# Attention mask by TensorE, transposed U by ScalarE alone, and the own chunks' scan states moved from GpSimd to VectorE, in a two-block hybrid layer on eight cores

## The chip, the cores and the metric

One Trainium2 chip; the program runs on 8 cores, each of which computes 128 of the 1024 positions of the output and exchanges nothing with the others. The metric is the device time in microseconds (us) of the slowest core.

## The reference, cut to what matters

Two layers follow each other. The change touches the first one only, and there two branches that both start from the normalised input `h`: a sliding-window attention and a state-space scan.

```python
# attention: blocks of queries against a window of 128 keys before them
logits = einsum(q, k) * HEAD_DIM ** -0.5
mask   = band_ok & (key_pos >= 0)
logits = where(mask, logits + bias, NEG_INF)
m      = maximum(max(logits), sink)            # per query and head
p      = exp(logits - m)
denom  = sum(p) + exp(sink - m)
out    = (p / denom) @ v
# state-space branch: 32 groups of 16 channels, 64 complex states each
bu = u @ b_bar                                  # real and imaginary
h[t] = a * h[t-1] + bu[t]                       # associative scan over t
y  = re(h) @ c_re - im(h) @ c_im + d_skip * u
```

After them come gates, a merge, an MLP of 4096 hidden units and a second layer with three branches. They are the larger part of the time and are not touched.

## The kernel before, in words

Each core handles its 128 positions and 16 before them (144 in all). The bass program writes out each engine's instructions by hand; what orders them is semaphores. TensorE (PE) counts its finished tiles in one semaphore, `tile_done`; the lists `WORK` and `BANK` (lines 72 to 198) give each tile its turn and its PSUM bank(s), in rotation over 8 banks. `filled` (line 383) waits until PE has finished a tile, `freed` (386) until the tile was evicted from its bank, and `begin` (552) makes PE wait until the previous owners of its banks are evicted. So PE runs one fixed sequence, and an engine that evicts late holds PE back.

The sequence around the change, with PE's lines: queries and keys (654 to 660); scores of four units `s` 0 and 1 (`scores`, 662); values `vt` (700); U transposed, eight tiles `ut` (708); scores 2 and 3; the input matrices transposed, eight tiles `et` (720); chunk sums `v`, eight tiles (728), which wait for all `ut` evictions; then, for each of four units, `turned` (probabilities transposed, `pt`), one gate tile `g` and `weighted` (`o`), with `kernels` (`kt`, 738) after the second; gates 4 to 6; the attention's output product `at` 0 and 1; and the branch output `y` (768), which waits for three things (765 to 767): `l_in` (the shifted kernels `Lm`, copied by 16 DMAs of the SP queue), `h_ready` (the states, from VectorE) and `fxg_ready` (from ScalarE).

VectorE (DVE) does for a unit of the attention `biased` (1323: logits times a scale plus the bias, out of PSUM) and `soft` (1336: mask, row maximum, maximum with the sink, its negative, the sink minus it), later `normalise` (1348). It copies every second `ut` tile (1364) and every second `v` tile (1374, by `chunk_out`, 416). Then it computes the imaginary part of `FX` (1379 to 1381, `fx_ready`, on which `kernels` waits) and the scan: three levels over the chunks of the past (1387 to 1406), each two multiplications and two additions with a wait after all but the first; after level 0 the diagonal is added to `Kt` (1402, `k_ready`), which lets SP issue the copies into `Lm`; after level 1 a memset gives `w0_free`, on which ScalarE waits to write `FXg`; then the tail's sum (1408 to 1414) and the core's own 18 chunk states (1418 to 1430, `h_ready`). The own states need `S`, what the own chunks give among themselves.

`S` is made by GpSimd (POOL, 1746 to 1765): it copies 17 columns of `V` and doubles the lag five times (1, 2, 4, 8, 16), each time two multiplications and two additions over up to 32 x 16 elements per partition, 20 instructions and one copy. `own_read` tells VectorE that `V` was read, `local_ready` that `S` is finished. Ahead of it POOL clears `Lm` (1749).

ScalarE (ACT) does the exponentials (`exps`, 1016), copies `vt`, every second `ut` (1034), all `et` (1058) and every second `v` (1062), then the copies of `pt`, `kt`, `o` and the gates, and four large copies into `FXg` (1094).

The arithmetic of a wait in this program: `link` issues an instruction and makes its engine wait for its end.

Of the kernel before, what the change touches and what calls it, by code (L numbers as in the profile page):

```python
# [11 lines left out]
P = 128  # L12
# [6 lines left out]
HEADS, KV, HD = 8, 2, 64  # L19
# [189 lines left out]
def hybrid_kernel(nc, io, out):  # L209
# [4 lines left out]
    with ctx:  # L214
# [23 lines left out]

        QT, KT = at("QT", [P, QG, N1], 172), at("KT", [P, NKEY], 174.25)
        VT = at("VT", [P, 4, P], 175.375)  # L240
        bias, mask = at("bias", [P, HEADS, SPAN], 177.5), at("mask", [P, 2, SPAN], 183.75)
        prob = at("prob", [P, 4, QG, SPAN], 89.5)
        PT1, PT2 = at("PT1", [P, 2, QG, QT_ROWS], 185.375), at("PT2", [P, 2, QG, QT_ROWS], 187.625)
        AO = at("AO", [P, QG, N1], 102)
# [68 lines left out]
        def column(name, n):  # L313
            size = -(-n // 8) * 32 / KB
            _col[0] += size
            return at(name, [P, n], _col[0] - size)[:]
        half_neg, eps, ssb = column("half_neg", 1), column("eps", 1), column("ssb", TAU)
        gains = {n: column(n + "_gains", KD) for n in ("mix", "mlp")}
        sink, mx, nm, den, es, rd = (column(n, HEADS if n == "sink" else 16) for n in ("sink", "mx", "nm", "den", "es", "rd"))
# [37 lines left out]
        a_ready, m1r_ready, m1i_ready, fx_ready, kd_ready, l_zero = (  # L357
            sem(n) for n in ("a_ready", "m1r_ready", "m1i_ready", "fx_ready", "kd_ready", "l_zero"))
        pow_ready, fxg_ready, fx9_ready = sem("powers_ready"), sem("fx_grouped"), sem("fx_ninth_ready")
        own_read, local_ready = sem("own_chunks_copied"), sem("local_states_ready")  # L360
        w0_free, kdiag_ready = sem("scan_level0_read"), sem("k_diagonal_ready")
        k_ready, l_in = sem("k_ready"), sem("l_filled")
        h_ready, z_ready, z2_ready = sem("h_ready"), sem("z_ready"), sem("z2_ready")
# [104 lines left out]
        def _(sp):  # L468
# [31 lines left out]
            for t in range(4, 6):  # L500
# [4 lines left out]
            sp.dma_start(sink, bass.AP(io["sinks"].tensor, 0, [[0, P], [1, HEADS]])).then_inc(consts_in, 16)  # L505
            sp.dma_start(dsk[0:32], io["d_skip"]).then_inc(ssm_in, 16)
            sp.dma_start(eye16[0:32], io["eye16"]).then_inc(ssm_in, 16)
            sp.dma_start(mask[0:QT_ROWS], bass.AP(io["key_mask"].tensor, 0, [[0, QT_ROWS], [1, 2 * SPAN]]).rearrange(
                "p (n s) -> p n s", n=2)).then_inc(mask_in, 16)
            for t in range(6, TAU):  # L510
                x_chunk(t)
# [36 lines left out]
        def _(pe):  # L548
# [113 lines left out]
            def scores(u):  # L662
                n, g = u // 2, u % 2
                hp = slice(g * HD, (g + 1) * HD)
                begin(("s", u))
                for j in range(QG):
                    o = W4 * (j // 2) + SPAN * (j % 2)
                    last = mm(psum(("s", u), 2)[0:QT_ROWS, o:o + SPAN], QT[hp, j, n * QT_ROWS:(n + 1) * QT_ROWS],
                              KT[hp, n * QT_ROWS:n * QT_ROWS + SPAN], start=(j % 2 == 0), stop=True, skip_group_check=True)
                end(last, ("s", u))  # L670

            def turned(u):
# [22 lines left out]
                wide(("g", i), PANEL["g", i], 0, KD, N1, rows(XN, WINDOW, NKEY))  # L695
            for key in (("q", 0), ("q", 1), ("k", 0)):
                freed(pe, key)
            scores(0)
            scores(1)
            begin(("vt", 0))  # L700
# [228 lines left out]
        def _(act):  # L929
# [74 lines left out]
            for t in range(4, TAU):  # L1004
                if t + 1 < TAU:
                    x_square(t + 1)
                else:
                    act.wait_ge(xn_in, 16)
                    A(SQN[:], XN[:], ACT.Square, scale=1.0 / 32).then_inc(xn_sq, 1)
                u_out(t - 4)  # L1010
                x_high(t)
            root("n0", "win", NKEY, RN)
            for t in range(TAU - 4, TAU):
                u_out(t)
# [16 lines left out]
            filled(act, ("vt", 0))  # L1031
            A(VT[:].rearrange("p n d -> p (n d)"), psum(("vt", 0)), ACT.Copy).then_inc(evicted[BANK["vt", 0]], 1)
            exps(1)
            for i in range(0, 8, 2):
                filled(act, ("ut", i))
                A(U[:, 4 * i:4 * i + 4, :].rearrange("p g h -> p (g h)"), psum(("ut", i)), ACT.Copy
                  ).then_inc(evicted[BANK["ut", i]], 1)
# [189 lines left out]
        def _(dve):  # L1227
# [63 lines left out]
            for t in range(4, TAU):  # L1291
                if t + 1 < TAU:
                    x_sum(t + 1)
                x_low(t)
                if t + 2 == TAU:
                    dve.wait_ge(pow_ready, 1)
                    down_r, down_i = powers(Ar[:, TAU - 1::-1, :]), powers(Ai[:, TAU - 1::-1, :])
                    link(TT(M1r[:], over_tc(Bbr[:]), down_r, ALU.mult))
                    link(TT(mft[:], over_tc(Bbi[:]), down_i, ALU.mult))
                    TT(M1r[:], M1r[:], mft[:], ALU.subtract).then_inc(m1r_ready, 1)  # L1300
                if t + 1 < TAU:
                    x_mean(t + 1)
            root("n0", "win", NKEY, RN)
# [19 lines left out]
            def biased(u):  # L1323
                n, g = u // 2, u % 2
                filled(dve, ("s", u))
                if u == 0:
                    dve.wait_ge(b_in, 16)
                    dve.wait_ge(mask_in, 16)
                    dve.wait_ge(consts_in, 32)
                L = prob[0:QT_ROWS, u]  # L1330
                q = slice(0, QT_ROWS)
                STT(halves(L.rearrange("p j s -> p (j s)")), halves(psum(("s", u), 2)[q])[:, :, 0:2 * SPAN], HD ** -0.5,
                    halves(bias[q, 4 * g:4 * g + 4, :].rearrange("p j s -> p (j s)")), ALU.mult, ALU.add
                    ).then_inc(evicted[BANK["s", u]], 1)

            def soft(u):
                n, g = u // 2, u % 2
                L = prob[0:QT_ROWS, u]
                q = slice(0, QT_ROWS)
                c = slice(4 * u, 4 * u + 4)  # L1340
                freed(dve, ("s", u))
                link(TT(L, L, mask[q, n:n + 1, :].to_broadcast([QT_ROWS, QG, SPAN]), ALU.add))
                link(nc.vector.reduce_max(mx[q, c], L, AX.X))
                link(TT(mx[q, c], mx[q, c], sink[q, 4 * g:4 * g + 4], ALU.max))
                link(TS(nm[q, c], mx[q, c], -1.0, None, ALU.mult))
                TT(es[q, c], sink[q, 4 * g:4 * g + 4], mx[q, c], ALU.subtract).then_inc(nm_ready, 1)

            def normalise(u):
                q, c = slice(0, QT_ROWS), slice(4 * u, 4 * u + 4)
# [11 lines left out]
            biased(1)  # L1361
            soft(1)
            normalise(0)
            for i in range(1, 8, 2):
                filled(dve, ("ut", i))
                nc.vector.tensor_copy(U[:, 4 * i:4 * i + 4, :].rearrange("p g h -> p (g h)"), psum(("ut", i))
                                      ).then_inc(evicted[BANK["ut", i]], 1)
            normalise(1)
            biased(2)
            biased(3)  # L1370
# [11 lines left out]
            dve.wait_ge(fx_ready, 1)  # L1382
            all_freed(dve, "v", 8)

            dve.wait_ge(a_ready, 2)
            link(nc.vector.memset(W[0][:, :, :, 0:1], 0.0))
            for level in range(3):
                src = V[:, :, :, 0:CH - OWNCH] if level == 0 else W[level - 1][:]
                dst = W[level][:, :, :, int(level == 0):]
                n = dst.shape[3]  # L1390
                same, cross = same_power(1 << level, n), cross_power(1 << level, n)
                e, l, t = src[:, :, :, 0::2], src[:, :, :, 1::2], tr[:, :, :, 0:n]
                TT(t, e, same, ALU.mult).then_inc(dchain, 1)
                TT(dst, src[:, ::-1, :, 0::2], cross, ALU.mult).then_inc(dchain, 1)
                chain[0] += 2
                dve.wait_ge(dchain, chain[0])
                link(TT(t, t, l, ALU.add))
                link(TT(dst, dst, t, ALU.add))  # L1398
                if level == 0:
                    dve.wait_ge(kdiag_ready, 1)  # L1400
                    freed(dve, ("kt", 0))
                    TT(Kt[:, :, 0:C], Kt[:, :, 0:C], kd[:], ALU.add).then_inc(k_ready, 1)
                    dve.wait_ge(own_read, 1)
                if level == 1:
                    nc.vector.memset(H0[:], 0.0).then_inc(w0_free, 1)
                    dve.wait_ge(w0_free, 1)
# [13 lines left out]
            TT(HB[:], PWx[:], over_h(H0[:, ::-1]), ALU.mult).then_inc(dchain, 1)  # L1420
            chain[0] += 2
            dve.wait_ge(dchain, chain[0])
            dve.wait_ge(local_ready, 1)
            link(TT(HA[:], HA[:], S[:], ALU.add))
            filled(dve, ("pt", 3))
            Hg = H[:].rearrange("p (a b) h -> p a b h", b=2)
# [171 lines left out]
        def _(pool):  # L1598
# [139 lines left out]
            for n, (src, dst) in enumerate(((Bbr, BBr), (Bbi, BBi))):  # L1738
# [4 lines left out]
                    pool.wait_ge(kd_ready, 2 * n + g2 + 1)  # L1743
            TT(kd[:], dsk[0:32].rearrange("p (a o) -> p a o", o=1).to_broadcast([32, PAIRS, C]),
               eye16[0:32].rearrange("p (o c) -> p o c", o=1).to_broadcast([32, PAIRS, C]), ALU.mult).then_inc(kdiag_ready, 1)
            filled(pool, ("s", 3))
            link(nc.gpsimd.memset(S[:, :, :, 0:1], 0.0))
            filled(pool, ("v", 7))
            nc.gpsimd.memset(Lm[:], 0.0).then_inc(l_zero, 1)
            all_freed(pool, "v", 8)  # L1750
            nc.gpsimd.tensor_copy(S[:, :, :, 1:], V[:, :, :, CH - OWNCH:CH - 1]).then_inc(own_read, 1)
            pool.wait_ge(own_read, 1)
            for lag in (1, 2, 4, 8, 16):
                n = OWNCH - 1 - lag
                m0, m1 = S0[:, :, :, 0:n], S1[:, :, :, 0:n]
                TT(m0, S[:, :, :, 1:1 + n], same_power(lag, n), ALU.mult).then_inc(pchain, 1)
                TT(m1, S[:, ::-1, :, 1:1 + n], cross_power(lag, n), ALU.mult).then_inc(pchain, 1)
                chain[0] += 2
                pool.wait_ge(pchain, chain[0])
                link(TT(m0, m0, m1, ALU.add))  # L1760
                ins = TT(S[:, :, :, 1 + lag:], S[:, :, :, 1 + lag:], m0, ALU.add)
                if lag == 16:
                    ins.then_inc(local_ready, 1)
                else:
                    link(ins)

            def gained(name, x, dst, gain):

# [130 lines left out]
```

## Time and profile before

| | us |
|---|---|
| median of 3 runs | 488.13 |
| the three runs | 486.73, 488.13, 512.04 |
| the execution that was profiled | 486.92 |
| its span on the slowest core (core 4), first to last instruction | 484.9 |
| spans of the 8 cores | 481.3 to 484.9 |

The profile shows one execution on its slowest core. PE is matmul, PEld the loading of its weights, DVE VectorE, ACT ScalarE, POOL GpSimd, SP the queue that issues most DMAs. L12 is line 12 of the kernel. In a timeline row stand: start in us, length in us (of the whole group, if it is several instructions), engine, line, operation, output<-input, shapes, xcount, and in brackets the idle time of the engine before it and what ended it. A matmul in f32 appears as several passes in the count.

### The profile page before, as it was taken

The numbers are of one execution on the slowest core, as the hardware profiler recorded it, in microseconds if no ns is written. First come the engines' busy times: TensorE is split into PE (matmuls) and PEld (weight loads), VectorE is DVE, ScalarE is ACT, GpSimd is POOL, SyncE is SP. The second block draws the span as 40 slices with busy tenths as digits, with TensorE's granted clock in tenths as the row PEclk, the third lists the DMA queues.
The fourth block names the chain that finished last, engine by engine and source line by source line (L and its number), as shares of the span: only waits on it lengthen the run. The fifth ranks groups of instructions, "written<-read, shape, count | busy, mean of one in ns | idle before, by whom it ended". The sixth has DMA issues, their size and how long they took to land.

```text
span 484.9 us, 9283 instructions; the slowest of 8 cores (481.3 to 484.9 us)
## 1 busy us (share of the span) xinstructions
PE 458.1 (94%) x3310; PEld 413.3 (85%) x3310; DVE 231.6 (48%) x324; ACT 159.4 (33%) x291; POOL 119.5 (25%) x174
## 2 busy tenths in 40 slices
PE   1899999998999999999999999999999999999995
PEld 0678888996899999899999999999979999786463
DVE  4755997889896230333222100002463513884283
ACT  4733620596354412221111011011104116873052
POOL 2358999869991010010000000000000000000000
PEclk9989999999899899999999999999999999999999
DMA  7897219304286698546879987876467898999941
GB/s 204 278 278 178 93 57 332 132 3 144 99 110 209 219 372 295 180 174 233 275 215 308 368 280 258 268 258 255 134 229 240 283 326 296 306 364 339 345 153 45
DMA packets 24703, 110.79 MB, mean 228 GB/s; under 512 B 6507, under 2 KB 10452, under 8 KB 12628
## 3 DMA queue, kind: packets, MB, share of 16 engines
q1 hardware_dynamic: 23932, 109.55, 67.8%
q10 hardware_dynamic: 728, 0.65, 1.1%
q8 instruction: 29, 0.48, 0.4%
q14 instruction: 14, 0.11, 0.1%
HBM read 107.86 MB, written 1.15 MB: 225 GB/s over the span
## 4 chain that ended last, share of the span: by engine, by line
PE 80%; DVE 12%; issue 3%; DMA 3%; ACT 2%; DVEq 0%; SPq 0%; POOLq 0%; ACTq 0%
PE acc L570 34%; PE acc L817 13%; PE acc L900 4%; PE acc L630 3%; PE acc L636 3%; PE acc L633 3%; PE acc L878 3%; PE acc L873 3%; PE acc L874 3%; DMA raw<-in_panels 3%; PE acc L597 2%; PE acc L703 2%; PE acc L837 1%; PE acc L734 1%; DVE W L1398 1%
## 5 line engine op out<-in xcount | busy, mean ns | idle before, releaser
L570 PE MATMUL acc<-xh,raw 128*128 128x144 f32 (+1 forms) x896 | 107.8, 282 | 0.8 <-DVE xh L1470 0.8
L570 PEld LDWEIGHTS acc<-xh,raw 128*128 128x128 f32 x896 | 106.8, 191 | 2.0 <-issue 2.0
L817 PE MATMUL acc<-HID,raw 128*128 128x144 f32 x512 | 63.2, 286 | 0.0
L817 PEld LDWEIGHTS acc<-HID,raw 128*128 128x128 f32 x512 | 62.9, 190 | 0.0
L570 PE MATMUL acc<-XN,raw 128*128 128x144 f32 x320 | 40.9, 288 | 0.4 <-DVE V L421 0.4
L570 PEld LDWEIGHTS acc<-XN,raw 128*128 128x128 f32 x320 | 39.8, 191 | 1.3 <-issue 1.2
L1548 DVE TENSOR_TENSOR WL<-raw,WH 128x1024 fp32r<-128x1024 f32 x32 | 38.0, 1223 | 5.9 <-ACT WH L1191 4.8
L1191 ACT ACTIVATE WH<-raw 128x1024 fp32r<-128x1024 f32 x32 | 33.0, 1055 | 22.7 <-DMA raw<-in_panels 19.4
L1241 DVE SCALAR_TENSOR_TENSOR MS<-acc,RM 128x144 f32<-128x144 f32 x2 | 0.6, 308 | 82.4 <-ACT RM L942 82.4
L630 PE MATMUL acc<-WUH,XPH 128*128 128x512 f32 x64 | 20.1, 429 | 11.1 <-ACT WUH L972 10.9
L1128 ACT ACTIVATE SQ<-acc 128x288 f32<-128x288 f32 x8 | 3.3, 411 | 77.8 <-PE acc L817 58.7
L1609 POOL TENSOR_TENSOR rstd<-rstd,half_neg 128x1 f32<-128x1 f32 x1 | 0.6, 563 | 111.3 <-DVE rstd L1591 111.3
L1609 POOL TENSOR_TENSOR lnr<-lnr,half_neg 128x1 f32<-128x1 f32 x1 | 0.6, 577 | 106.3 <-DVE lnr L1510 106.3
L1482 DVE TENSOR_TENSOR R<-R,RH 128x288 f32<-128x288 f32 x16 | 7.3, 458 | 38.2 <-ACT R L1152 38.0
L630 PEld LDWEIGHTS acc<-WUH,XPH 128*128 128x128 f32 x64 | 12.4, 199 | 15.4 <-issue 13.2
L1152 ACT ACTIVATE R<-acc 128x288 f32<-128x288 f32 x16 | 6.6, 410 | 51.5 <-PE acc L570 51.5
L873 PE MATMUL acc<-WH,X2H 128*128 128x512 f32 x48 | 19.0, 397 | 0.3 <-DVE WL L1548 0.3
L633 PE MATMUL acc<-WUH,XPL 128*128 128x512 f32 x64 | 18.7, 418 | 0.0
L874 PE MATMUL acc<-WL,X2H 128*128 128x512 f32 x48 | 18.7, 390 | 0.0
L636 PE MATMUL acc<-WUL,XPH 128*128 128x512 f32 x64 | 18.6, 417 | 0.0
L570 PE MATMUL acc<-xg,raw 128*128 128x144 f32 x128 | 17.0, 289 | 1.0 <-DVE xg L1470 0.9
L570 PEld LDWEIGHTS acc<-xg,raw 128*128 128x128 f32 x128 | 16.0, 190 | 1.8 <-issue 1.7
(346 smaller groups left out, 798.8 us busy)
## 6 DMA issues: line engine op xcount, KB each, us to landing
raw<-in_panels SPq DMA_DIRECT2D x93, 1024.0 KB, 6.7
xp<-in_x_strided SPq DMA_DIRECT2D x8, 512.0 KB, 11.7
XN<-in_x_window SPq DMA_DIRECT2D x1, 1088.0 KB, 8.5
raw<-in_panels SPq DMA_DIRECT2D x2, 512.0 KB, 7.4
b_scr<-brow ACTq DMA_DIRECT2D x1, 612.0 KB
xres<-in_x_window SPq DMA_DIRECT2D x1, 576.0 KB, 6.6
wst<-in_w_s SPq DMA_DIRECT2D x1, 512.0 KB, 9.9
fin<-in_final_row SPq DMA_DIRECT2D x1, 512.0 KB, 12.2
```

Source lines behind the costliest of these rows:

```text
L570: last = mm(tiles(key, n)[:, j, :], panel(p)[:, at_ + j * kb + k, :], x(k), start=(k == 0), stop=(k == kb - 1))
L597: last = mm(psum(key)[:, 0:n], ones[:], sq_[:, k, 0:n], start=(k == 0), stop=(k == KD - 1))
L630: mm(dst, XPH[:, t % 2, KW * h + k, :], halves(h, WUH)[:, k, :], start=(h == 0 and k == 0), stop=False)
L633: mm(dst, XPL[:, t % 2, KW * h + k, :], halves(h, WUH)[:, k, :], start=False, stop=False)
L636: last = mm(dst, XPH[:, t % 2, KW * h + k, :], halves(h, WUL)[:, k, :], start=False, stop=(h == 1 and k == KW - 1))
L817: last = mm(tiles(("fo", i), N1)[:, j, :], panel(p)[:, k, :], HID[:, BLOCKS * h + k, :], start=(h == 0 and k == 0), stop=(h == 1 and k == ...
L873: mm(dst, x, hi[:, k, :], start=first and k == 0, stop=False, skip_group_check=True)
L874: mm(dst, x, lo[:, k, :], start=False, stop=False, skip_group_check=True)
L878: last = mm(dst, lo_of[:, 4 * h + 2 * j + k, :], hi[:, k, :], start=False, stop=last_one and k == 1, skip_group_check=True)
L900: last = mm(psum((n + "p", m)), v[:, k, :], panel(p, KW)[:, k, :], start=(k == 0), stop=(k == KW - 1))
L1191: A(WH[half_slot(p, j)][:], raw[:, SLOT[p], j * HALF:(j + 1) * HALF], ACT.Copy).then_inc(w_hi, 1)
L1548: TT(WL[s][:], raw[:, SLOT[p], j * HALF:(j + 1) * HALF], WH[s][:].bitcast(f32), ALU.subtract).then_inc(w_lo, 1)
```

## The change

The key mask is loaded as one row on one partition, rounded to f32r by ScalarE together with a row of ones, and PE adds it by two matmuls (ones transposed times the mask, 400 columns) at the start of each unit's scores; VectorE's addition of the mask in `soft` goes. The negative maximum is made in one operation from the row maximum and a negated copy of the sinks. ScalarE copies all eight `ut` tiles. VectorE makes `S` itself, after the diagonal of `Kt` and before scan level 1: pairs of chunks are combined first (8 pairs), then lags 1, 2 and 4 over the pairs, then the odd chunks, 20 instructions over 4 to 9 x 32 elements per partition; POOL does none of it.

```diff
+        nsink = column("nsink", HEADS)
...
-            sp.dma_start(mask[0:QT_ROWS], bass.AP(io["key_mask"].tensor, 0, [[0, QT_ROWS], [1, 2 * SPAN]]).rearrange(
+            sp.dma_start(mask_f[0:1], bass.AP(io["key_mask"].tensor, 0, [[0, 1], [1, 2 * SPAN]]).rearrange(
                 "p (n s) -> p n s", n=2)).then_inc(mask_in, 16)
...
                 begin(("s", u))
+                for b in range(2):
+                    mm(psum(("s", u), 2)[0:QT_ROWS, W4 * b:W4 * b + 2 * SPAN].rearrange("p (j s) -> p j s", j=2), ones_r[0:1],
+                       mask[0:1, n:n + 1, :].to_broadcast([1, 2, SPAN]), start=True, stop=False, skip_group_check=True)
                 for j in range(QG):
...
-                              KT[hp, n * QT_ROWS:n * QT_ROWS + SPAN], start=(j % 2 == 0), stop=True, skip_group_check=True)
+                              KT[hp, n * QT_ROWS:n * QT_ROWS + SPAN], start=False, stop=True, skip_group_check=True)
...
+            pe.wait_ge(mask_set, 2)
             scores(0)
...
+            act.wait_ge(mask_in, 16)
+            A(mask[0:1], mask_f[0:1], ACT.Copy).then_inc(mask_set, 1)
+            act.wait_ge(consts_set, 1)
+            A(ones_r[0:1], ones[0:1, 0:QT_ROWS], ACT.Copy).then_inc(mask_set, 1)
             root("n0", "win", NKEY, RN)
...
-            for i in range(0, 8, 2):
+            for i in range(8):
                 filled(act, ("ut", i))
                 A(U[:, 4 * i:4 * i + 4, :].rearrange("p g h -> p (g h)"), psum(("ut", i)), ACT.Copy
...
+                    dve.wait_ge(consts_in, 32)
+                    link(TS(nsink, sink, -1.0, None, ALU.mult))
...
-                    dve.wait_ge(mask_in, 16)
-                    dve.wait_ge(consts_in, 32)
...
-                link(TT(L, L, mask[q, n:n + 1, :].to_broadcast([QT_ROWS, QG, SPAN]), ALU.add))
                 link(nc.vector.reduce_max(mx[q, c], L, AX.X))
-                link(TT(mx[q, c], mx[q, c], sink[q, 4 * g:4 * g + 4], ALU.max))
-                link(TS(nm[q, c], mx[q, c], -1.0, None, ALU.mult))
-                TT(es[q, c], sink[q, 4 * g:4 * g + 4], mx[q, c], ALU.subtract).then_inc(nm_ready, 1)
+                link(STT(nm[q, c], mx[q, c], -1.0, nsink[q, 4 * g:4 * g + 4], ALU.mult, ALU.min))
+                TT(es[q, c], sink[q, 4 * g:4 * g + 4], nm[q, c], ALU.add).then_inc(nm_ready, 1)
...
-            for i in range(1, 8, 2):
-                filled(dve, ("ut", i))
-                nc.vector.tensor_copy(U[:, 4 * i:4 * i + 4, :].rearrange("p g h -> p (g h)"), psum(("ut", i))
-                                      ).then_inc(evicted[BANK["ut", i]], 1)
...
+            own, even = V[:, :, :, CH - OWNCH:], S[:, :, :, 2:OWNCH:2]
+            def raised(src, lag, n):
+                m0, m1 = S0[:, :, :, 0:n], S1[:, :, :, 0:n]
+                TT(m0, src, same_power(lag, n), ALU.mult).then_inc(dchain, 1)
+                TT(m1, src[:, ::-1], cross_power(lag, n), ALU.mult).then_inc(dchain, 1)
+                chain[0] += 2
+                dve.wait_ge(dchain, chain[0])
+                link(TT(m0, m0, m1, ALU.add))
+                return m0
+            def own_states():
+                m = raised(own[:, :, :, 0:OWNCH - 2:2], 1, OWNCH // 2 - 1)
+                link(TT(even, m, own[:, :, :, 1:OWNCH - 2:2], ALU.add))
+                for lag in (1, 2, 4):
+                    n = OWNCH // 2 - 1 - lag
+                    m = raised(even[:, :, :, 0:n], 2 * lag, n)
+                    link(TT(even[:, :, :, lag:], even[:, :, :, lag:], m, ALU.add))
+                m = raised(S[:, :, :, 0:OWNCH:2], 1, OWNCH // 2)
+                link(TT(S[:, :, :, 1:OWNCH:2], m, own[:, :, :, 0:OWNCH:2], ALU.add))
...
+            link(nc.vector.memset(S[:, :, :, 0:1], 0.0))
...
                     TT(Kt[:, :, 0:C], Kt[:, :, 0:C], kd[:], ALU.add).then_inc(k_ready, 1)
-                    dve.wait_ge(own_read, 1)
+                    own_states()
...
-            dve.wait_ge(local_ready, 1)
             link(TT(HA[:], HA[:], S[:], ALU.add))
...
-            filled(pool, ("s", 3))
-            link(nc.gpsimd.memset(S[:, :, :, 0:1], 0.0))
             filled(pool, ("v", 7))
             nc.gpsimd.memset(Lm[:], 0.0).then_inc(l_zero, 1)
-            all_freed(pool, "v", 8)
-            nc.gpsimd.tensor_copy(S[:, :, :, 1:], V[:, :, :, CH - OWNCH:CH - 1]).then_inc(own_read, 1)
-            pool.wait_ge(own_read, 1)
-            for lag in (1, 2, 4, 8, 16):
...
```

## Rows read from the trace of the kernel before

**Rows 1.** The page's first part: busy time, share of the span, instructions of each engine.

```profile
PE 458.1 (94%) x3310; PEld 413.3 (85%) x3310; DVE 231.6 (48%) x324; ACT 159.4 (33%) x291; POOL 119.5 (25%) x174
```

**Rows 2.** The chain that ended last, in order of time: start us, us, what.

```profile
106.24 0.69 DVE V L421
...
153.23 3.69 PE acc L774 x128
```

**Rows 3.** Timeline of TensorE, 50 to 162 us.

```profile
65.35 1.07 PE L630 MATMUL acc<-WUH,XPH 128*128 128x512 f32 x4
66.25 1.07 PE L633 MATMUL acc<-WUH,XPL 128*128 128x512 f32 x4
...
80.59 2.28 PE L668 MATMUL acc<-KT,QT 64*72 64x200 f32 x16 [0.85 <-ACT KT L1029]
...
106.92 0.67 PE L679 MATMUL acc<-ident,prob 72*128 72x72 f32 x8
107.97 4.16 PE L570 MATMUL acc<-XN,raw 128*128 128x144 f32 x32 [0.38 <-DVE V L421]
...
118.33 0.65 PE L691 MATMUL acc<-PT,VT 72*64 72x288 f32 x2
121.64 0.43 PE L747 MATMUL acc<-FXr,BBr 128*32 128x128 f32 x8 [2.67 <-DVE FXi L1381]
121.86 0.43 PE L747 MATMUL acc<-FXi,BBi 128*32 128x128 f32 x8
...
125.60 4.22 PE L570 MATMUL acc<-XN,raw 128*128 128x144 f32 x32
...
148.47 4.08 PE L570 MATMUL acc<-AO,raw 128*128 128x144 f32 x32
```

**Rows 4.** Timeline of VectorE, 50 to 162 us.

```profile
83.54 0.99 DVE L1342 TENSOR_TENSOR prob<-prob,mask 72x800 f32<-72x800 f32 x1
...
92.18 2.47 DVE L1366 COPY U<-acc 128x512 f32<-128x512 f32 x4
...
105.51 5.23 DVE L421 COPY V<-acc 64x512 f32<-64x512 f32 x7
...
111.72 3.18 DVE L1379 TENSOR_TENSOR FXi<-nCi,Ar 128x2048 f32<-128x2048 f32 x1
...
122.08 0.09 DVE L1386 MEMSET W<- 128x32 f32 x1 [0.79 <-DVE FXi L1381]
...
143.53 0.97 DVE L1398 TENSOR_TENSOR W<-W,tr 128x448 f32<-128x448 f32 x1
...
148.11 0.19 DVE L1414 TENSOR_TENSOR H<-TLS 128x32 f32<-128x32 f32 x1
148.41 0.76 DVE L1418 TENSOR_TENSOR HA<-PWr,H 128x576 f32<-128x576 f32 x1
149.08 0.75 DVE L1420 TENSOR_TENSOR HB<-PWx,H 128x576 f32<-128x576 f32 x1
...
150.94 1.91 DVE L1430 TENSOR_TENSOR H<-HA,HB 64x288 f32<-64x288 f32 x4 [0.17 <-DVE HA L1424]
```

**Rows 5.** Timeline of GpSimd, 106 to 162 us.

```profile
111.65 1.10 POOL L1756 TENSOR_TENSOR S<-S,PWr 128x512 f32<-128x512 f32 x1
...
147.82 0.31 POOL L1761 TENSOR_TENSOR S<-S,S 128x32 f32<-128x32 f32 x1
```

**Rows 6.** Timeline of ScalarE, 50 to 162 us.

```profile
57.38 1.28 ACT L941 ACT_TABLE_LOAD   x1 [2.82 <-PE acc L597]
...
92.68 2.02 ACT L1036 ACTIVATE U<-acc 128x512 f32<-128x512 f32 x4
96.63 4.03 ACT L1060 ACTIVATE ET<-acc 128x512 f32<-128x512 f32 x8 [1.93 <-PE acc L723]
...
145.64 1.91 ACT L1097 ACTIVATE FXg<-FXi 64x2048 f32<-64x2048 f32 x1
```

**Rows 7.** Stretches of TensorE: us, length, busy (count), granted clock, DMA share, GB/s.

```profile
124.00:126.00 2.00, 2.00 (x25) 0.56 0.00 0
```

More of the change, by code:

```diff
@@ L240, in hybrid_kernel @@
         VT = at("VT", [P, 4, P], 175.375)
-        bias, mask = at("bias", [P, HEADS, SPAN], 177.5), at("mask", [P, 2, SPAN], 183.75)
+        bias, mask_f = at("bias", [P, HEADS, SPAN], 177.5), at("mask_f", [P, 2, SPAN], 84.5)
+        mask, ones_r = at("mask", [P, 2, SPAN], 183.75, f32r), at("ones_r", [P, QT_ROWS], 86.25, f32r)
         prob = at("prob", [P, 4, QG, SPAN], 89.5)
@@ L359, in hybrid_kernel @@
         pow_ready, fxg_ready, fx9_ready = sem("powers_ready"), sem("fx_grouped"), sem("fx_ninth_ready")
-        own_read, local_ready = sem("own_chunks_copied"), sem("local_states_ready")
+        mask_set = sem("mask_rounded")
         w0_free, kdiag_ready = sem("scan_level0_read"), sem("k_diagonal_ready")
@@ L1745, in _ @@
                eye16[0:32].rearrange("p (o c) -> p o c", o=1).to_broadcast([32, PAIRS, C]), ALU.mult).then_inc(kdiag_ready, 1)
-            filled(pool, ("s", 3))
-            link(nc.gpsimd.memset(S[:, :, :, 0:1], 0.0))
             filled(pool, ("v", 7))
             nc.gpsimd.memset(Lm[:], 0.0).then_inc(l_zero, 1)
-            all_freed(pool, "v", 8)
-            nc.gpsimd.tensor_copy(S[:, :, :, 1:], V[:, :, :, CH - OWNCH:CH - 1]).then_inc(own_read, 1)
-            pool.wait_ge(own_read, 1)
-            for lag in (1, 2, 4, 8, 16):
[L1754 to L1765, printed above, removed]
             def gained(name, x, dst, gain):
```

## The prediction

> **What bounds the kernel now.** I read the page's first part, then the chain, then the timelines of the engines from 50 to 162 us. The page shows TensorE (PE) busy for 94% of the span and every other engine for at most 48% [rows 1]: a gain must remove PE work or a PE wait. The chain then says where PE waits. From about 106 to 152.85 us it runs along VectorE (DVE), from the copies of V to the last state `H`, and goes back to PE with `y` at 153.23 [rows 2]. After that PE works through the rest, 331.7 us of it on this core, and nothing of that part is edited. So the question is when `y` starts.
>
> In that stretch PE's own timeline has almost no slack [rows 3]. It loses 0.7 us before 106.92 and 0.38 before 107.97 (copies of V by DVE [rows 2, 3]), 2.67 before 121.64 (`fx_ready`), and after that wait it runs slow: eight groups of `kt` and eight transposes take 3.96 us (121.64 to 125.60), where the first groups start 0.22 us apart (8 x 0.22 = 1.76) and eight transposes cost 0.67, so 2.5 would do. The granted clock shows why: 0.56 of full speed, that is 1.2 GHz for most of the stretch [rows 7]. Loss 1.45 us. PE reaches `y` at 152.55 (148.47 + 4.08) and DVE is ready at 152.85: both arrive together. Whatever makes DVE faster alone gains at most what PE's own waits hold.
>
> **The price of a DVE instruction.** After GpSimd (POOL) has ended at 148.13 [rows 5], DVE's rows follow one rule [rows 4]. 576 elements last 0.76 us: 0.60 at 0.96 elements per ns, and 0.16. The next one, not linked, starts 0.67 later (0.60 + 0.07); a linked one of 32 elements costs 0.30 from start to start (0.03 + 0.27). So: elements/960 us plus 0.07 or 0.27. While POOL computes, 448 elements last 0.97 us [rows 4] where the rule has 0.62.
>
> **Change, part by part.**
>
> *Mask on PE.* Eight f32r matmuls of 400 columns. Four of 512 columns in f32r start 0.90 us behind four others [rows 3], 0.225 each, so 400 cost 0.18 and eight 1.4 us, on PE's path. From above: scores in f32 take 2.28 us for eight of 200 columns [rows 3], 0.57 per 400, 4.6 in all. From below: nothing hides them, as they stand behind the wait for the keys. I take 1.4, the row of the same type. ScalarE (ACT) rounds mask and ones ahead of `root`, where it idles 2.82 us [rows 6]; two activations at about 0.5 (512 elements: 0.505 [rows 6]) fit. The negated sinks cost DVE 0.3 us in a stretch where it waits for PE later anyway. One DMA row instead of 72 frees nothing that is waited for.
>
> *Softmax and U.* DVE loses four mask additions (0.99 + 0.1 each [rows 4]), four small linked operations (0.30) and four U copies (2.4 us [rows 4]): 8 us less between 82 and 105. ACT gets four U copies, 2.0 us. But `v` is set by PE, which is 1.4 us later, and 0.3 more since the second pair of scores now waits for ACT's second U copy. So V's last tile comes 1.75 us later, at 107.95. DVE, which was late by 4 us, is now ready for it: the last tile's two copies take 2 x 0.75 (5.23/7 [rows 4]) and end at about 109.65, where they ended at 110.74. DVE starts 1.1 us earlier from there on. ACT began U at 92.68, right behind the exponentials; it now begins 0.7 later (two units' masks) and ends at 93.4 + 8 x 0.505 = 97.45, PE comes to `et` at 97.7: cover of a quarter of a us; ACT's ET copies were waiting for PE by 1.93 us [rows 6].
>
> *POOL leaves.* Its 20 operations, 111.65 to 148.13 [rows 5], lie beside DVE's stretch. From `FXi` to the first memset DVE took 10.36 us (111.72 to 122.08 [rows 4]); by the rule three operations of 2048 elements and the waits take 7.2 + 0.7 = 7.9. From the memset to the sum of `H0` it took 26.03 (122.08 to 148.11); by the rule: memset 0.19, level 0 (four of 1760) 8.2, `Kt` 0.6, level 1 (four of 896) 4.6, memset 0.25, level 2 (four of 448) 2.75, tail 1.27 + 1.2, together 19.05. Relief 2.45 + 7.0 = 9.4 us.
>
> *Own states on DVE.* 20 operations, five groups of four, of 256, 224, 192, 128 and 288 elements: 4352 in all, 4.53 us; each group one unlinked and three linked, 0.88, so 4.4. Sum 8.9, and a memset 0.2. Bounds: 5.9 if all ran at 0.07, and 15.9 if each were 0.35 longer, as the 448 elements beside POOL are. I take 8.9: its parts stand in rows after POOL's end.
>
> The Trainium skill (VectorE: DVE Perf Modes, "The TRN2 errata") gives an SBUF instruction of VectorE 58 cycles besides its elements, and says that many small tiles pay the fixed cost each; by the 58 cycles the 20 operations would be an estimated 4.53 + 20 x 0.06 = 5.7 us. The linked rows here show 0.27 [rows 4], which speaks for the larger sum.
>
> *Sum.* `h_ready`: 152.85 - 1.1 - 9.4 + 8.9 + 0.2 = 151.45, and `y` could start at 151.85: 1.4 us earlier. The two other inputs of `y`: `k_ready` comes some 6 us earlier, with it the copies into `Lm`. `FXg` on ACT comes later, since `w0_free` now stands behind the own states: about 141.5, four copies of 1.93, 149.2; it has 2.3 us to spare.
>
> PE: it loses 1.75 and regains the 1.1 of V waits, the 2.67 and the 1.45, so it reaches `y` at 149.1 and waits 2.75 us for DVE (`fx_ready` at 109.65 + 1 + 7.2 = 117.85 is ahead of PE, which comes to `kt` at 119.65). That is the wait that stood before `kt` (2.67), moved. I expect the same answer from the clock: 1.2 GHz for some us, and about 1.5 us lost in `y`, which is PE work without cover. So 1.4 gained and 1.5 given back: the profiled execution's 486.92 comes to 487.0. The profiled execution lies 1.2 below the median of the three runs and 0.2 above the lowest.
>
> **Rivals.**
>
> A. *The own states are cheap, PE becomes the bound.* At 5.9 us DVE is ready at 148.45, before PE at 149.1; `y` starts at 149.4, PE doesn't wait and the clock stays: 486.9 - 3.8 = 483.1. For it: the lower bound above. Against: 15 of the 20 operations are linked. The Trainium skill's 58 cycles (VectorE: DVE Perf Modes, "The TRN2 errata") point to this case.
>
> B. *The relief doesn't come: DVE's long operations are slow for another reason than POOL.* Then DVE pays 8.9 on top of what it took: `h_ready` at 160.85, 8 us late, and 1.5 of the clock: 496.4; with half of the relief 491.7. It decides from a relief of 8 us downwards: there DVE is later than now. For it: the rule rests on a few rows after 148 us. Against: the 448 elements beside POOL, 0.35 us above a rule that three sizes after POOL's end obey.
>
> C. *ACT becomes the bound.* If the 2.0 us of U copies all reach PE (cover 0.25), V and DVE's start come 2 us later: 489.0.
>
> D. *The clock stays full in spite of the wait*: 485.5. And if the mask matmuls cost f32's 4.6, all comes 3.2 later: 490.2.
>
> **Numbers.** The forecast with its neighbour D, 485.3 to 488.7: 0.54. A 0.18, B 0.16, C 0.12 (with the dear mask). The range 483 to 490.5 holds the forecast, most of A, C, and leaves out B's greater part and a gain below A, some 0.17. A measurement of this kernel can tell about 2% from no change, 9.7 us: faster than 477.2 would need more than all waits that PE has here (about 5 us): 0.01. Slower than 496.6 needs B in full and something besides: 0.04. Within: 0.95.
>
> **What would show it.** Right: no mask addition and no POOL work after the memset of `Lm`; mask matmuls 0.18 us apart; DVE's 2048-element operations at 2.3 us instead of 3.1 and level 2 at 0.62; 20 small operations in about 9 us; `kt` without a wait; a wait of 2 to 3 us before `y`, and a clock near 0.5 just behind it; `y` starting 0.5 to 2 us earlier. Wrong: long DVE operations that stay long (B), no wait before `y` (A), PE waiting for ACT between `ut` and `v` (C), or a time that moves with what lies behind `y`.

## The result, and the profile after

The changed kernel takes 489.89 us in the median (488.72 to 491.24, 8 runs) where the kernel before takes 487.64 in runs beside it. The ratio is 1.0055, with a 95% interval from 1.0036 to 1.0074: a small loss, surely above zero, where the forecast had no change (487.0). The profiled execution took 489.81 us, its slowest core (core 2) spans 488.3. Ratios leave out the runs in which the cores of one die ran at a lower clock than those of the other (before, three of eight, at 508.7 to 512.0 us), and where too few runs are left no ratio is given and only rows of the disputed stretch are read. The experiments below ran on several chips; on some of them the granted clock stood at 0.81 on nearly all cores ahead of the scores, and no time is compared across chips.

The page's first part, with the columns of [rows 1]:

```profile
PE 462.1 (95%) x3318; PEld 414.0 (85%) x3318; DVE 221.9 (45%) x334; ACT 162.0 (33%) x297; POOL 83.5 (17%) x152
```

GpSimd (POOL) lost 36 us of work and VectorE (DVE) 10. TensorE (PE) gained 4.0, and eight instructions more, which are the mask's matmuls. At a median of 0.35 us each these do not make up the 4.0, so other matmuls became longer. The chain of waits, in order of time, shows some of them:

```profile
95.76 1.50 PE acc L673 x8
97.78 2.86 PE acc L673 x8
100.64 5.57 PE acc L729 x32
106.21 7.16 PE acc L740 x64
...
156.60 3.69 PE acc L780 x128
```

Two units of scores, the same eight matmuls, last 1.50 and then 2.86 us. From the end of the copies of V the chain runs on DVE, as in [rows 2], and it comes back with `y` at 156.60. From there to the end of the span are 331.7 us, as many as before: what the change does is done by then. TensorE's timeline (as [rows 3]):

```profile
80.14 0.55 PE L669 MATMUL acc<-mask,ones_r 1*72 1x400 f32 x2 [0.96 <-ACT KT L1039]
80.62 1.57 PE L673 MATMUL acc<-KT,QT 64*72 64x200 f32 x8
82.13 0.58 PE L669 MATMUL acc<-mask,ones_r 1*72 1x400 f32 x2
...
84.14 7.41 PE L709 MATMUL acc<-raw,XN 128*128 128x128 f32 x64
...
95.22 0.54 PE L669 MATMUL acc<-mask,ones_r 1*72 1x400 f32 x2 [0.17 <-ACT U L1046]
...
97.71 2.93 PE L673 MATMUL acc<-KT,QT 64*72 64x200 f32 x8
100.57 1.11 PE L729 MATMUL acc<-ident,M1r 128*128 128x128 f32 x4
...
124.61 0.42 PE L753 MATMUL acc<-FXr,BBr 128*32 128x128 f32 x8
...
149.83 4.08 PE L572 MATMUL acc<-AO,raw 128*128 128x144 f32 x32
156.60 0.41 PE L780 MATMUL acc<-Lm,U 128*18 128x128 f32 x8 [2.68 <-DVE H L1457]
```

Cut at the same four places, this gives for the slowest core before and after:

| us | before (core 4) | after (core 2) | difference |
|---|---|---|---|
| start of the scores | 80.59 | 80.14 | -0.45 |
| scores to first `v` | 19.11 | 25.91 | +6.80 |
| `v` itself | 7.38 | 7.31 | -0.07 |
| end of `v` to `at` | 41.39 | 36.47 | -4.92 |
| `at` to `y` | 4.76 | 6.77 | +2.01 |
| `y` to the end | 331.67 | 331.70 | +0.03 |

The sum is the 3.4 us between the spans. Everything behind `v` gained 2.9 us; the stretch from the scores to `v`, where the mask was put, lost more than twice that. The granted clock in that stretch (columns of [rows 7]):

```profile
96.00:98.00 2.00, 2.00 (x11) 0.94 0.27 111
98.00:100.00 2.00, 2.00 (x7) 0.50 0.00 0
100.00:102.00 2.00, 2.00 (x9) 0.50 0.00 0
102.00:104.00 2.00, 2.00 (x11) 0.50 0.00 0
104.00:106.00 2.00, 2.00 (x18) 0.86 0.00 0
156.00:158.00 2.00, 1.40 (x52) 1.00 1.01 344
```

PE is busy throughout (2.00 of 2.00 us) and yet runs at 0.50, that is 1.2 GHz, for more than 6 us. Before, no core shows this between scores and `v`; after, all eight do, at different times from 82 us on. Behind the wait before `y` the clock stays at 1.00 here; it falls there on two cores of eight.

The price of the mask at the full clock is read from the weight loads of two units (the weight loads' timeline, after; then, as a second view, before):

```profile
80.11 0.20 PEld L669 LDWEIGHTS acc<-mask,ones_r 1*72 1x72 f32 x2 [1.35 <-issue]
80.62 1.22 PEld L673 LDWEIGHTS acc<-KT,QT 64*72 64x72 f32 x8 [0.31 <-issue]
82.12 0.20 PEld L669 LDWEIGHTS acc<-mask,ones_r 1*72 1x72 f32 x2 [0.28 <-issue]
82.64 1.22 PEld L673 LDWEIGHTS acc<-KT,QT 64*72 64x72 f32 x8 [0.31 <-issue]
84.14 0.63 PEld L709 LDWEIGHTS acc<-raw,XN 128*128 128x128 f32 x5 [0.28 <-issue]
```

```profile
80.56 1.96 PEld L668 LDWEIGHTS acc<-KT,QT 64*72 64x72 f32 x16 [1.25 <-issue]
82.80 0.52 PEld L703 LDWEIGHTS acc<-raw,XN 128*128 128x128 f32 x4 [0.28 <-issue]
```

Before, 16 loads run through without a break and two units take 2.21 us (80.59 to 82.80). After, a unit takes 2.0: loads stand still for 0.31 us between mask and scores and for 0.28 between scores and the next mask. Such a gap stood before only at the end of a pair of units. So a unit costs 0.90 us more, of which the two mask matmuls are 0.5 (80.14 to 80.62) and the broken row 0.4 (a unit's scores take 1.51 us between two masks, 80.62 to 82.13, and 1.1 in a row of two units); four units 3.6 us. That leaves of the 6.80: 0.17 for the wait for U, and 3.0 for the clock (1.36 in the fourth unit, 1.93 in `et` against a stretch at full clock, less 0.27 that `et` waited before).

VectorE's timeline (as [rows 4]) and ScalarE's:

```profile
115.70 2.26 DVE L1383 TENSOR_TENSOR FXi<-nCi,Ar 128x2048 f32<-128x2048 f32 x1
118.06 2.29 DVE L1384 TENSOR_TENSOR mft<-Cr,Ai 128x2048 f32<-128x2048 f32 x1
...
123.53 0.09 DVE L1413 MEMSET S<- 128x32 f32 x1 [0.79 <-DVE FXi L1385]
...
132.65 0.43 DVE L1394 TENSOR_TENSOR S<-V,PWr 128x256 f32<-128x256 f32 x1
...
141.58 1.09 DVE L1421 TENSOR_TENSOR tr<-W,PWr 128x896 f32<-128x896 f32 x1
...
146.94 0.62 DVE L1422 TENSOR_TENSOR W<-W,PWx 128x448 f32<-128x448 f32 x1
...
154.33 1.91 DVE L1457 TENSOR_TENSOR H<-HA,HB 64x288 f32<-64x288 f32 x4 [0.17 <-DVE HA L1451]
```

```profile
101.78 0.60 ACT L1070 ACTIVATE ET<-acc 128x512 f32<-128x512 f32 x1 [3.82 <-PE acc L729]
...
152.20 1.91 ACT L1107 ACTIVATE FXg<-FXi 64x2048 f32<-64x2048 f32 x1
```

The 2048-element operations fell from 3.18 to 2.3 us, and the own states take 8.93 (132.65 to 141.58). ScalarE still waits for PE at `et`, and ends `FXg` at 154.11, before `y`.

### The profile page after: what moved, and what is told of

It is laid out like the page before. It is cut to its first block, busy times and chain, and to the rows that moved or that the text cites. A ratio compares the mean times of both kernels' runs of the same rounds, so it can differ in the third digit from the quotient of the medians.

```text
span 488.3 us, 9277 instructions; the slowest of 8 cores (482.7 to 488.3 us)
## 1 busy us (share of the span) xinstructions
PE 462.1 (95%) x3318; PEld 414.0 (85%) x3318; DVE 221.9 (45%) x334; ACT 162.0 (33%) x297; POOL 83.5 (17%) x152
## 4 chain that ended last, share of the span: by engine, by line
PE 75%; DVE 12%; DMA 5%; issue 3%; ACT 2%; DVEq 0%; SPq 0%; POOLq 0%; ACTq 0%
PE acc L572 33%; PE acc L823 13%; DMA raw<-in_panels 5%; PE acc L906 4%; PE acc L632 3%; PE acc L635 3%; PE acc L638 3%; PE acc L599 2%; PE acc L673 2%; PE acc L709 2%; PE acc L740 1%; PE acc L843 1%; PE acc L884 1%; PE acc L879 1%; PE acc L880 1%
## 5 line engine op out<-in xcount | busy, mean ns | idle before, releaser
L1201 ACT ACTIVATE WH<-raw 128x1024 fp32r<-128x1024 f32 x32 | 32.9, 1054 | 24.2 <-DMA raw<-in_panels 20.9
## 6 DMA issues: line engine op xcount, KB each, us to landing
xp<-in_x_strided SPq DMA_DIRECT2D x8, 512.0 KB, 11.6
raw<-in_panels SPq DMA_DIRECT2D x2, 512.0 KB, 7.0
wst<-in_w_s SPq DMA_DIRECT2D x1, 512.0 KB, 10.2
fin<-in_final_row SPq DMA_DIRECT2D x1, 512.0 KB, 12.4
```

Of the source, the lines that this page charges most:

```text
L1201: A(WH[half_slot(p, j)][:], raw[:, SLOT[p], j * HALF:(j + 1) * HALF], ACT.Copy).then_inc(w_hi, 1)
```

## The experiments

Ratios are to the kernel before, in runs on the same chip.

**The mask alone, and the change without it.** First the kernel before with nothing but the mask on PE:

```diff
                 begin(("s", u))
+                for b in range(2):
+                    mm(...[0:QT_ROWS, ...], ones_r[0:1], mask[0:1, n:n + 1, :].to_broadcast([1, 2, SPAN]), start=True, stop=False, ...)
...
-                link(TT(L, L, mask[q, n:n + 1, :].to_broadcast([QT_ROWS, QG, SPAN]), ALU.add))
```

> The kernel before with only the mask moved to TensorE (one row). Theories 1 and 2: 23.7 to 25.6 us from the first score to the first v, v ends 5 to 6 us later, VectorE was 2 us late for the copies and regains that, so y comes 3 to 4 us later: 490 to 491. Theory 3: 487 to 488, only the 2 us of the matmuls in a stretch where VectorE was late anyway.

> The same kernel as in the first run with the mask on TensorE (one row) as the only change. Theories 1 and 2: 23.7 to 25.6 us from the first score to the first v, time 490 to 491. Theory 3: 487 to 488.

The first time gave no interval. The second gave 1.0115 (1.0069 to 1.0161), and in both the clock falls to 0.50 between scores and `v` on all eight cores; two stretches of TensorE, core 4, second time, ahead of the fall and in it:

```profile
80.00:82.00 2.00, 2.00 (x10) 0.81 0.93 315
86.00:88.00 2.00, 2.00 (x11) 0.50 0.00 0
```

Then the changed kernel with those lines undone, the mask added by DVE again:

> The changed kernel with the mask added by VectorE again and no mask matmul; all else stays changed. Theories 1 and 2: clock 1.00 and 19.1 us from the first score to the first v; VectorE has idle time for its four additions (4.4 us), V's last copy ends about 2.9 us earlier than before the change against v's end, so the time is 487.1 - 2.5 = 484.6. Theory 3: the stretch goes back but the time stays above 488.5, since the own states would keep y late.

> The same kernel as in the first run without mask matmuls. Theories 1 and 2: clock 1.00, 19.1 us from the first score to the first v, y starts 2 to 3 us earlier than in the kernel before, time 484.6. Theory 3 (own states on VectorE cost more than their relief): above 488.5.

> The changed kernel with the mask added by VectorE, all else as changed, on a chip at its full clock. Theory (mask on TensorE is the whole loss): no fall of the clock between scores and v, scores to y 70 to 71 us where before had 72.6, ratio 0.996 to 1.000. Rival (the gain on the other chip came from its lower clock): 1.002 to 1.005.

The second of the three has an interval: 0.9961 (0.9918 to 1.0005). The clock fell to 0.50 in that stretch on 0, 1 and 0 of eight cores. First scores to `et` take about 16 us there (15.9 to 16.8 on seven of the second run's cores) where the kernel with the mask alone takes 21.7 to 21.9 on the same chip. So the mask on PE by itself makes the kernel before slower by 0.7 to 1.6%, no less than the whole change did on its chip (0.4 to 0.7%), and without it the rest is no loss. That the last of these runs would be at full clock did not come true: it met a chip at 0.81 too.

**The form of the mask's matmuls.** If their small size lets the clock fall, the same sum by more rows and columns should not. With the mask on 128 partitions and ones/128 as weights:

```diff
-            A(mask[0:1], mask_f[0:1], ACT.Copy).then_inc(mask_set, 1)
+            A(mask[:], mask_f[:], ACT.Copy).then_inc(mask_set, 1)
...
-            A(ones_r[0:1], ones[0:1, 0:QT_ROWS], ACT.Copy).then_inc(mask_set, 1)
+            A(ones_r[:], ones[:, 0:QT_ROWS], ACT.Copy, scale=1.0 / P).then_inc(mask_set, 1)
```

> The changed kernel, but the mask matmuls use all 128 rows of the array instead of one (the mask on 128 partitions, times 1/128): same columns, same number, same sum. Before, the time from the first score matmul to the first v matmul was 19.1 us on every core; in the changed kernel it is 23.7 to 25.6, with a granted clock of 0.5 for some us. Theory 1 (a matmul with one active row leaves TensorE so little to do that its clock falls): the clock stays at 1.00 here, the stretch is 19.1 + 8 x 0.255 = about 21.3 us, the time 489.9 - 3.3 = 486.6. Theory 2 (the scores' small stretch, with its waits, is what the clock answers to, and any 2 us more in it do the same): the stretch stays at 24 to 25.5 us, the time at 489.9. Theory 3 (the own states on VectorE cost more than the relief, the clock is a side show): time within 1 us of 489.9.

> The same kernel as in the first run of the mask over 128 rows, now against a chip whose clock stands at its upper level ahead of the scores. Theory 1 (one active row leaves the array too little to do): granted clock 1.00 from the first score matmul to the first v matmul on nearly all cores, 21.3 us between them, time 489.9 - 3.3 = 486.6. Theory 2 (the scores' small stretch with its waits is what the clock answers to, whatever the rows): 0.5 for some us on most cores, 23.5 to 25.5 us, time about 489.9.

The second gave 1.0084 (1.0034 to 1.0133); the clock fell on 5 of 8 cores in the first and on 4 of 8 in the second. Next, 128 weight columns as well, beside the changed kernel once more, on a chip at full clock:

```diff
-            A(ones_r[:], ones[:, 0:QT_ROWS], ACT.Copy, scale=1.0 / P).then_inc(mask_set, 1)
+            A(ones_r[:], ones[:], ACT.Copy, scale=1.0 / P).then_inc(mask_set, 1)
```

> The changed kernel, unedited, so that the others of this call have it on the same chip. Ratio to the kernel before 1.004 to 1.010 by all theories, a clock of 0.5 between the scores and v on seven or eight of the eight cores, 23 us or more from the first score to the first v.

> The mask matmuls over 128 rows and 128 columns of the array (of 72 output columns only are used), else as the kernel with 128 rows. If what counts is how much of the array works (a milder theory 1: one row 8 of 8 cores fell, 128 rows of 72 columns 4 of 8), fewer cores fall than 4, and the ratio to the kernel before is 1.003 to 1.006, what 2.7 us of matmuls cost when the clock stays. If the length of the stretch counts whatever the matmuls fill (theory 2): 4 cores or more, 1.008.

The changed kernel repeats its loss: 1.0064 (1.0036 to 1.0092). With the full array the clock stays at 1.00 from the scores to `v` on all eight cores and `y` starts 73.4 us after the scores on each of them (after: 74.8 to 76.5; before: 72.6). Yet the time is 1.0071 (1.0040 to 1.0102). Its slowest core (3) reaches `y` 73.3 us after the scores, 3.1 sooner than the slowest core (1) of the changed kernel beside it, and takes 334.3 us from there where that one takes 332.5. TensorE's timeline of this core at `y`, and then its clock:

```profile
153.76 0.63 PE L780 MATMUL acc<-Lm,U 128*18 128x128 f32 x8 [2.65 <-DVE H L1457]
154.57 0.68 PE L780 MATMUL acc<-Lm,U 128*18 128x128 f32 x8
...
157.91 0.40 PE L780 MATMUL acc<-Lm,U 128*18 128x128 f32 x8
```

```profile
96.00:98.00 2.00, 2.00 (x12) 1.00 0.39 164
...
154.00:156.00 2.00, 2.00 (x44) 0.50 0.94 328
```

Four groups of `y` stand 0.8 us apart instead of 0.44: 1.5 us, the price that the prediction had given to the wait before `y`. It is paid on cores 1, 2, 3 and 6, and these span 486.9 to 488.1 us; the other four span 482.1 to 484.5. What lies behind `y`, in work that no version touches, differs by core besides (329.7 to 331.4 us from `y` on the four cores without the fall). In the mean of the cores, over the runs that the ratios use, the full array spans 484.5 us, the changed kernel 486.4 and the kernel before 483.0: the average core gains 1.8, but the time is that of the slowest core, and there no gain shows. Here the slowest core pays for the fall behind `y`, in the changed kernel for the one ahead of `v`; why the slowest core lies further from the mean with the full array stays open. Whether the 200 KB that this kernel reads for its mask delay the start instead was asked by the same kernel again, and by a second one, run twice, that reads one row and clears the other 127:

```diff
+            A(mask[:], XN[:, 0:2, 0:SPAN], ACT.Copy, scale=0.0).then_inc(mask_zero, 1)
...
-            A(mask[:], mask_f[:], ACT.Copy).then_inc(mask_set, 1)
+            A(mask[0:1], mask_f[0:1], ACT.Copy, scale=float(P)).then_inc(mask_set, 1)
```

> The kernel with ones/128 on 128 rows and 128 columns a second time: its first time gave 1.0071 although y came 3 us earlier on each core, with first scores at 78.7 to 81.3 us (mean 80.1; before 78.7). Theory 1 (the 200 KB of its mask, read ahead of the last chunks of x, delay the start): first scores at 79.5 to 80.5 in the mean again, ratio 1.004 to 1.008. Theory 2 (chance of one profile, the slowest of eight cores): first scores at 78.5 to 79, ratio 1.000 to 1.003.

> Same matmuls of 128 rows and 128 columns, but only one row of the mask comes from memory (1.6 KB), the other 127 are zeros. Theory 1 (transfer delays the start): clock full between scores and v on all 8 cores, first scores at 78.5 to 79.2, start of the scores to y 73.4, ratio 0.999 to 1.003, some 2 us under the changed kernel. Theory 2 (chance): no difference from the run with 128 rows loaded. Theory 3 (the clock goes by the data that change, not by the rows and columns of the array that are taken): the clock falls to 0.5 between scores and v as with one row, ratio 1.006.

> The mask by matmuls of 128 rows and 128 columns with one row from memory, for a chip at its full clock. At the lower clock it fell between scores and v on 5 of 8 cores. Theory 1 (few rows and columns let the clock fall): at full clock it falls on 0 or 1 of 8 cores, as with 128 rows loaded, scores to y 73.4, mean span of the cores 1 to 2 us under the changed kernel's 486, ratio 1.002 to 1.007. Theory 2 (the 127 zero rows count as idle): it falls on most cores, ratio 1.006 to 1.010.

All three met a chip at 0.81 and have no interval. First scores come at 80.4, 80.4 and 81.0 us in the mean of the cores, with 200 KB or with 1.6: the transfer is not the cause. But the clock fell between scores and `v` on 3, 5 and 3 of 8 cores. So the full array held the clock on the one chip at full clock, and not on those at 0.81. Cores with such a fall, over all runs:

| mask's matmuls | ahead of the scores at 1.00 | at 0.81 |
|---|---|---|
| 1 row, 72 columns | 24 of 24 | 24 of 24 |
| 128 rows, 72 columns | not run | 9 of 16 |
| 128 rows, 128 columns | 0 of 8 | 11 of 24 |
| none | 0 of 16 | 1 of 48 |

That the mask's matmuls bring the falls is shown by the first and the last line. What in them does it is not: rows and columns shift the share, and do not decide alone.

The chip at full clock also prices the mask and the fall apart. From the scores to the first `v` the full array, whose clock stays, takes 22.8 us on each core; the kernel that has the mask on DVE and ScalarE's copies of U (the second of the next three) takes 19.3; the changed kernel takes 24.2 to 25.9. So the mask costs 3.5 us without a fall (3.6 by the weight loads above), and the fall 1.4 to 3.1 us more.

**The own states and the copies of U.** The own states back on GpSimd, with the mask left on PE, then with the mask on DVE too; and U's copies shared again:

```diff
-                    own_states()
+                    dve.wait_ge(own_read, 1)
```

```diff
-            for i in range(8):
+            for i in range(0, 8, 2):
                 filled(act, ("ut", i))
```

> The changed kernel with the own chunks' states on GpSimd again (lags 1 to 16), the mask on TensorE and the rest stay. By the sum (relief 9.4 us, own states 8.9 and a memset 0.2) nearly nothing: 489.9 to 490.9, VectorE's 2048-element operations back at 3.1 us. Theory 3: 487.5 or less.

> Mask on VectorE and the own states on GpSimd, as before the change; U on ScalarE alone and the short softmax stay. Against the kernel with only the mask back on VectorE (0.9961 of before) this shows the move of the own states. By the sum of the rows (relief 9.4 us, 8.9 and 0.2 put in its place) VectorE is ready for y 0.3 us later: 0.996 to 0.999, the 2048-element operations at 3.1 us. Theory 3 (own states dearer than their relief): 0.993 or less.

> The changed kernel with every second U tile copied by VectorE again. TensorE waits 0.17 us for ScalarE's U copy in the changed kernel, and VectorE has 4.9 us idle there: ratio to the changed kernel of this call 0.998 to 1.000. If ScalarE held v up: the first v would start 2 us earlier, 0.996.

The first has no interval; its clock fell between scores and `v` on all eight cores as in the changed kernel. The second, which leaves only ScalarE's copies of U and the shorter softmax of the whole change, gives 1.0004 (0.9983 to 1.0024): no difference. It starts `y` 70.9 to 71.4 us after the scores (before: 72.6), but its `y` waits longer than in the changed kernel (TensorE's timeline, core 3), and the clock falls behind that wait on all eight cores, so that `y` itself takes 5.0 to 6.1 us instead of 3.5:

```profile
150.18 0.41 PE L776 MATMUL acc<-Lm,U 128*18 128x128 f32 x8 [4.09 <-DVE H L1451]
```

From `at` to `y` it takes 7.8 to 8.2 us, with the own states on DVE 6.75. Not all of this belongs to the own states, since DVE adds the mask here and starts `FXi` 0.2 to 0.7 us later behind `v`. VectorE's timeline, core 3:

```profile
108.41 2.26 DVE L1377 TENSOR_TENSOR FXi<-nCi,Ar 128x2048 f32<-128x2048 f32 x1
...
139.37 1.28 DVE L1419 TENSOR_TENSOR W<-W,tr 128x448 f32<-128x448 f32 x1
...
146.96 0.76 DVE L1445 TENSOR_TENSOR HA<-HA,S 128x576 f32<-128x576 f32 x1 [0.70 <-POOL S L1782]
147.89 1.91 DVE L1451 TENSOR_TENSOR H<-HA,HB 64x288 f32<-64x288 f32 x4 [0.17 <-DVE HA L1445]
```

From the start of `FXi` to the last operations, on `H`, DVE takes 39.5 us on every core, in the changed kernel 38.6 and before 39.2. So the move is worth 0.9 us here, of which 0.70 are a wait for GpSimd's `S`, and 0.6 against the kernel before. Beside GpSimd's work the 448 elements last 1.28 us again (0.62 without it): the relief is GpSimd's absence. The third gives 1.0062 (1.0038 to 1.0085), as the changed kernel beside it: who copies U makes no difference that shows.

**A version that takes the wait before `y` away.** Mask on DVE, own states on DVE, and the first product of `FXi` moved to where DVE idles:

```diff
             normalise(0)
+            link(TT(early_i, over_tc(nCi[:]), up_r, ALU.mult))
...
-            link(TT(early_i, over_tc(nCi[:]), up_r, ALU.mult))
```

> Mask on VectorE as above, and the first product of the imaginary FX (2048 elements, 2.4 us) moved from behind the V copies to VectorE's idle time behind the first normalisation. If y is still held by VectorE (wait of 2.7 us before it), it starts up to 2.4 us earlier: 482.5 to 483.5. If the moved product delays the second scores' softmax and with it V's copies, the gain is 1 us or less: 484.

> As the run with the mask on VectorE, and the first product of FXi moved ahead, which shortens VectorE's stretch to y by 2 us. Theory: no wait before y, clock full at y, scores to y about 68.7, ratio 0.990 to 0.995. Rival (gain only at the lower clock): 1.000.

> Mask on VectorE and the first product of FXi ahead, for a chip at its full clock before the scores. Theory (mask on TensorE is the loss, own states on VectorE a gain): no fall of the clock between scores and v, no wait before y, scores to y 68 to 69 us (before 72.6), ratio 0.990 to 0.996. Rival (the gain of the two runs at the lower clock belongs to that clock): 0.998 to 1.002.

The first gave 0.9953 (0.9932 to 0.9974), half a per cent faster than the kernel before, on a chip at 0.81 where the mask on PE in 128 rows gave 1.0084. `at` to `y` is 4.83 us on every core, its own work and no wait:

```profile
144.77 4.90 PE L572 MATMUL acc<-AO,raw 128*128 128x144 f32 x32
149.60 0.46 PE L776 MATMUL acc<-Lm,U 128*18 128x128 f32 x8
```

Against the kernel without the early product on the same chip (0.9961 above) the time is the same, with medians of 518.02 and 518.01 us. `y` starts 68.7 to 69.6 us after the scores, there 70.0 to 70.9 on the seven cores without a fall ahead of `v`, and the mean core spans 509.6 us, there 510.7; in the time of the slowest core this does not show. The other two met chips at 0.81 as well and have no interval; their medians lie below before (511.64 against 514.94, 523.01 against 523.86). Whether it wins at full clock was not measured.

## Why the prediction was wrong

The step that failed is the first: "Mask on PE". Its working was the spacing of long matmuls, 0.18 us each and 1.4 in all. Measured at full clock it is 3.6, since two things were left out of it: the two mask matmuls of a unit hold its scores back by 0.48 us instead of 0.36, and they cut the scores' weight loads, which had run without a break, so that a unit's scores take 1.51 us instead of 1.1. And on top the clock answered, a term that the sum had at nothing in this stretch: 3.0 us on the slowest core. The prediction asked of the clock only at the waits, `kt` and `y`, and not what a new kind of PE work does to it. Together, with the wait for U (0.17, forecast 0.3), it is 6.8 where 1.75 stood.

The steps behind it held, most to a tenth. V's last tile was no longer late through DVE, `kt` has no wait. From `FXi` to the memset 7.83 us (7.9 in the sum), 20 small operations in 8.93 (8.9), the 448 elements in 0.62 (0.62). The relief is 9.7 us (9.4): from `FXi` to the sum of `H0` DVE took 36.4 us before and takes 26.7 now, the own states and their memset left out. It was GpSimd's absence, as argued, and rivals A (cheap own states) and B (no relief) fell. The Trainium skill's 58 cycles (VectorE: DVE Perf Modes, "The TRN2 errata"), a table row that the section itself finds too small for a single operation, had made the 20 operations an estimated 5.7 us; they took 8.93, and the measurement decides. The wait before `y` is 2.68 us (2.75). ScalarE kept its cover at `et`, so rival C fell.

The clock behind `y` was the second term off, the other way: 1.5 us were charged in full, and the slowest core did not pay them. The size is right where it is paid (1.5 in the groups of `y` above), but that is on two cores of eight in one profile of the changed kernel and on five in the other, while behind the wait before `kt`, as long (2.67 us), it fell on all eight before the change. Rival D, a clock that stays full, came true on the rest. The 490.2 that the prediction gives beside it for a dear mask (4.6 us) lies near the measured time by luck: it charges 1.0 too much for the mask and 1.5 for a fall behind `y` that the slowest core does not pay, and nothing for the 3.0 of the fall ahead of `v`.

So the forecast's own sum, corrected: 487.0 plus 5.05 for the stretch to `v`, less 1.5, less the 0.45 by which this core started its scores earlier, is 490.1; the profiled execution took 489.81.

The Trainium skill (TensorE: Matmul & The Clock Gate, "HAM oscillation — how this bites in real kernels") has the clock come down with gaps in PE's work. A fall behind a wait stands here too, at `kt` before the change, behind 2.67 us. The fall that decided here did not come with a longer gap: PE was busy 2.00 of 2.00 us in each stretch at 0.50 on the slowest core, and its waits ahead of the two pairs of scores (0.96 and 0.17 us) are as long with the full array (0.96 and 0.18), whose clock stayed at 1.00.

## What to carry to other kernels

An addition that another engine makes in its spare time isn't free on the engine that bounds the kernel: price it from the spacing before and behind it, weight loads included, not from the length of a matmul alone. Look at the granted clock in the stretch where a new kind of matmul comes in, on every core, since the time is that of the slowest. And a wait that is taken from one place can come up at the next: the 2.67 us before `kt` went, and 2.68 us came before `y`. Taking that one away too made `y` earlier, but the time no shorter than without it (medians of 518.02 and 518.01 us).

## What was not expected of the hardware

- The granted clock falls to 0.50 while TensorE is busy without a break: with one-row mask matmuls among the scores on 48 of 48 cores, without any on 1 of 64.
- Matmuls of two forms in turn cost 0.28 to 0.31 us of standing weight loads at each change, more than one of the two mask matmuls takes from its unit (0.24); what makes the gap was not tried.
- On several chips nearly all cores ran at a granted 0.81 ahead of the scores, and the kernel before took 514 to 534 us there instead of 487.6. The Trainium skill (TensorE: Matmul & The Clock Gate, "Seeing it yourself") names 13/16 (0.8125) as the step of a current limit that holds while a die's cores run dense matmuls; the 0.81 of these rows agrees. On the chip of the first result all eight cores had a mean of 0.98 to 0.99 under the same work. Why only some chips show the step was not looked into.
